# Norm roots on five token columns, and the last norm applied to token rows

## The chip, the cores and the metric

The kernel runs on one core of one Trainium2 chip. The metric is the device time of one execution in microseconds (us), the median of several runs; for the kernel before that is 1846.52 (three runs, 1846.22 to 1851.64). The engines are PE (TensorE, matrix products; "PEld" is its weight load), DVE (VectorE), ACT (ScalarE), POOL (GpSimd) and SP (SyncE, which here only issues DMAs). The clock of PE has two levels, 1.2 and 2.4 GHz; in the rows 0.50 is the lower and 1.00 the upper, and a value between them is a mean over a stretch that holds both.

## The reference

One inference step of a two-layer decoder trunk for 512 prompt tokens and 8 sample tokens, 1024 features. Every layer has two halves, each of which starts with a root-mean-square norm modulated by a conditioning vector, and the trunk ends in a fifth norm. What is computed at each norm:

```python
def _rmsnorm(x, g):
    xf = x.astype(jnp.float32)
    y = xf * lax.rsqrt(jnp.mean(xf * xf, axis=-1, keepdims=True) + EPS)
    return (y * g.astype(jnp.float32)).astype(x.dtype)
```

The modulated norm then takes `y * (1 + scale) + shift`, with scale and shift from one product of the conditioning vector with a large weight matrix ("ada"). Around the norms stand attention with a paged cache, a convolution and a feed-forward in layer 0, and retention and a feed-forward in layer 1.

## The kernel before

The activations X lie feature-major: 128 partitions, 8 feature tiles, 520 token columns (8 samples, then 512 prompt tokens). All projections are streamed as 244 blocks of weights through four slots; ACT splits each block into a high part (w_hi), DVE makes the low part (w_lo), and PE computes three products of high and low parts for each of 8 feature tiles (k) and two halves of 260 columns. H_hi and H_lo are the high and low parts of a normed, modulated X.

The five norms (i = 0 to 4) all have the same steps. ACT squares the eight feature tiles, POOL adds seven of them into sqa (L2431). PE (`norm`, L785 to L807) multiplies sqa and the last square by a stationary 128x128 matrix whose entries are all 1/1024 (L791), so that the mean of the squares of each token stands on all 128 partitions. DVE adds EPS (L1825, two operations of 128x260) and takes the reciprocal over 128x520 (L1828), ACT the root over 128x520 (rstd). DVE then makes scaled (L1848), the product of X, a coefficient and rstd, and with ACT's H_hi the part H_lo (L1865), for k = 0 to 7. PE's first products after a norm (`first_pair`, L839) take one k at a time as it becomes ready.

While DVE and ACT work on the root, PE does other work in program order: at norms 1 and 2 two groups of ada products from the slots `spare` (L718, 16 records each), at norm 3 two groups that turn ada rows into columns (L748, 8 records each), and then "idle" products whose result nobody reads (L807; 8, 8, 12 and 16 of them at norms 1 to 4). At norm 0 four early ada groups follow at once. Their eight half loads of 1 MB share four slots: SP issues halves 4 to 7 (L2548) only when PE has used the slot before, and the first four blocks of weights (L2541) stand behind them in SP's queue.

PSUM results other than the projections go through "jobs": four banks (Jp), used in an order written out by hand in `psum_jobs`, each emptied by ACT ("A") or DVE ("D"). `open_job` waits until the job four places earlier has been emptied.

A product in fp32 shows in the trace as two records, a transpose as one. The last norm: PE, DVE and ACT make rstd as above, DVE multiplies X by the weight g and rstd (YT, L2407, 8 operations), PE turns YT in 40 transposes of 128x128 (L712) into token rows, ACT and DVE copy them out of PSUM (yo), and SP issues ten stores (L596).

Of the kernel before, what the change touches and what calls it, by code (L numbers as in the profile page):

```python
# [99 lines left out]
IDLE_PRODUCTS = (0, 8, 8, 12, 16)  # L100
# [77 lines left out]
def psum_jobs():  # L178
# [5 lines left out]
    def norm(i):  # L184
        return [(("ss", i, 0), "D"), (("ss", i, 1), "D")]
# [52 lines left out]
    for g in range(ADA_EVEN, ADA_LATE, 2):  # L238
        jobs += norm(1) if g == ADA_EVEN else norm(2) if g == ADA_NORM else []
        jobs += [(("adr", g), "A"), (("adr", g + 1), "A"), (("ada", g), "D"), (("ada", g + 1), "D")]  # L240
# [31 lines left out]
    jobs += norm(3) + [(("ada", g), "D") for g in (ADA_LATE, ADA_LATE + 1)] + norm(4)  # L272
    for f in range(2):
        jobs += [(("y", tb, f), "D" if tb % 2 and f else "A") for tb in range(TB)] + [(("ys", f), "A")]
# [50 lines left out]
def build(nc, A):  # L325
# [208 lines left out]

    at[0] = g_at
    YT = sb("YT", [P, KD, T])
    yo = sb("yo", [P, 10, 512])
    assert at[0] <= free_at

    ctx = ExitStack()  # L540
    with ctx:
# [43 lines left out]
        osum_ready, y_ready = sem("osum_ready"), sem("y_ready")  # L585
        pair_dve = sem("pair_dve")
# [112 lines left out]
        def _(pe):  # L699
# [32 lines left out]

            def ada_pair(g0):

                for g in (g0, g0 + 1):
                    bank = open_job(("adr", g))
                    for half in range(2):
                        x = 2 * (g % 2) + half
                        pe.wait_ge(spare_loaded[x], 16 * ((g0 - ADA_EVEN) // 2 + 1))
                        mm = ada_half(bank, half, spare[:, x])  # L740
                    close(mm)
# [43 lines left out]
            def norm(i):  # L785

                pe.wait_ge(sq_used, (KD - 2) * (i + 1))
                banks = [open_job(("ss", i, c)) for c in range(2)]

                def mean(c, src, **kw):  # L790
                    return pe.matmul(banks[c][:, 0:CH], con[:, C_MEAN:C_MEAN + 1].broadcast_to((P, P)),  # L791
                                     src[:, c * CH:(c + 1) * CH], **kw)

                for c in range(2):
                    mean(c, sqa, start=True, stop=False)
                pe.wait_ge(sq_ready, KD * (i + 1))
                for c in range(2):
                    close(mean(c, sq[:, 1, :], start=False, stop=True))
# [6 lines left out]
                if i > 0:  # L805
                    for r in range(IDLE_PRODUCTS[i]):
                        pe.matmul(Gp[r % 2][:, 1, 0:CH], ident, con[:, C_COS:C_COS + CH], start=True, stop=True)  # L807
# [42 lines left out]
            def run(name, n0, bodies, kt, hi, lo, engine, first=None, between=None):  # L850
# [304 lines left out]

            def ffn(layer, i):
                norm(i)
                for t, ((_, kt), (n0, n1)) in enumerate(zip(THIRDS, ffn_starts(layer))):
                    pair = ADA_EVEN + 4 * t
                    run(("gu", layer, t), n0, kt // 2, KD, H_hi, H_lo, "gu", first=(h_ready, KD * i) if t == 0 else None)  # L1160
                    if layer == 0:
# [4 lines left out]
                        first=(g_ready, G_FFN[layer] + sum(x for _, x in THIRDS[:t])))  # L1166
# [170 lines left out]
            for f in range(2):  # L1337
                pe.wait_ge(y_ready, 4 * f + 4)
                for b in range(TB):
                    bank = open_job(("y", b, f))  # L1340
                    for k in range(4):
                        mm = turn(bank[:, k * P:(k + 1) * P], YT[:, 4 * f + k, NB + b * P:NB + (b + 1) * P])
                    close(mm)
                bank = open_job(("ys", f))
                for k in range(4):
                    mm = turn(bank[0:NB, k * P:(k + 1) * P], YT[:, 4 * f + k, 0:NB])
                close(mm)
# [3 lines left out]
        def _(act):  # L1351
# [26 lines left out]
            def squares(i):  # L1378
                for k in range(KD):
                    if i == 0:  # L1380
                        wait_emptied(act, "xs")
                    else:
                        act.wait_ge(x_ready, X_BEFORE[i] + k + 1)
                    if k >= 2:
                        act.wait_ge(sq_used, (KD - 2) * i + max(1, k - 2))
                    elif i > 0:
                        wait_emptied(act, ("ss", i - 1, 1))
# [379 lines left out]
            for f in range(2):  # L1767
                for b in range(TB + 1):
                    name = ("y", b, f) if b < TB else ("ys", f)
                    if jobs.emptied(name)[0] == "A":  # L1770
                        part = P if b < TB else NB
                        wait_job(act, name)
                        n.up(nc.scalar.activation(yo[0:part, 5 * f + b, :], Jp[jobs.bank(name)][0:part, :], ACT.Copy),
                             emptied["A"])
# [3 lines left out]
        def _(dve):  # L1778
# [43 lines left out]
            def rstd_parts(i):  # L1822

                for c in range(2):
                    n.up(v.tensor_scalar(rstd[:, c * CH:(c + 1) * CH], bank_of(("ss", i, c))[:, 0:CH],  # L1825
                                         EPS, None, ALU.add), emptied["D"])
                n.own(emptied["D"])
                n.up(v.reciprocal(rstd[:], rstd[:]), var_ready)  # L1828

            def modulate(i):  # L1830
# [10 lines left out]
                dve.wait_ge(rstd_ready, i + 1)  # L1841

                def scale(k):
                    if k >= 2:
# [3 lines left out]
                    n.up(v.scalar_tensor_tensor(scaled[:, k % 2, NB:T], X[:, k, NB:T], coef[:, k, 0:1],  # L1848
                                                rstd[:, NB:T], ALU.mult, ALU.mult), scaled_ready)
# [3 lines left out]
                if i == 0:  # L1853
# [4 lines left out]
                                     rstd[:, 0:NB].unsqueeze(1).broadcast_to((P, KD, NB)), ALU.mult))  # L1858
# [3 lines left out]
                for k in range(KD):  # L1862
# [5 lines left out]
                    if k + 2 < KD:  # L1868
                        scale(k + 2)

# [17 lines left out]
            rstd_parts(0)  # L1888
# [6 lines left out]

            dve.wait_ge(lf_act, 1)
# [261 lines left out]
            def ffn(layer, i):  # L2158
                rstd_parts(i)
                modulate(i)  # L2160
                if layer == 1:
                    ada_mod(ADA_LATE)
# [3 lines left out]
                for t, ((_, kt), (n0, n1)) in enumerate(zip(THIRDS, ffn_starts(layer))):  # L2166
# [34 lines left out]
                    for q in range(KD):  # L2201
                        lo(n1 + q + 2)
                        update(q, n1 + q, mod_at(layer, 5))
                    if layer == 0 and t < 2:
# [201 lines left out]
            for k in range(KD):  # L2406
                n.up(v.scalar_tensor_tensor(YT[:, k, :], X[:, k, :], vec[:, V_FING + k:V_FING + k + 1], rstd[:],  # L2407
                                            ALU.mult, ALU.mult), y_ready)
            for b in range(1, TB, 2):
                n.up(v.tensor_copy(yo[:, 5 + b, :], bank_of(("y", b, 1))[:, :]), emptied["D"])  # L2410
# [3 lines left out]
        def _(pool):  # L2414
# [5 lines left out]
            def sum_squares(i):  # L2420

                for k in range(1, KD - 1):
                    pool.wait_ge(sq_ready, KD * i + k + 1)
                    if k == 1:
                        if i > 0:
                            wait_emptied(pool, ("ss", i - 1, 1))
# [93 lines left out]
            sum_squares(4)  # L2520


        @block.sync
        def _(sp):
# [130 lines left out]
            ffn(1)  # L2655
            for f in range(2):
                cols = slice(f * 512, (f + 1) * 512)
                for b in range(TB):
                    wait_emptied(sp, ("y", b, f))
                    store(sp, A["y_prompt"][0, b * P:(b + 1) * P, cols], yo[:, 5 * f + b, :])  # L2660
                wait_emptied(sp, ("ys", f))
                store(sp, A["y_sample"][:, 0, cols], yo[0:NB, 5 * f + TB, :])
# [63 lines left out]
```

## Time and profile before

| | us |
|---|---|
| median of three runs | 1846.52 |
| time of the profiled execution | 1845.63 |
| its span (first to last instruction) | 1843.80 |
| PE busy | 1737.0 (94%) |
| DVE busy | 869.4 (47%) |
| ACT busy | 578.5 (31%) |
| POOL busy | 214.4 (12%) |
| mean granted clock of PE | 0.958 |
| chain that ended last | PE 84%, DVE 5%, POOL 4%, ACT 3%, DMA 1% |

Shares of the chain and of busy time are means over the whole span. PE is nearly always at work, and what a change of a norm can move is the short stretch at that norm, so the rows below are taken stretch by stretch. Times in rows are from the start of the span; "idle before" names what released an instruction that had to wait; "x16" is a number of instructions that stand in one row.

### The profile page before, as it was taken

To read this page: it belongs to the slowest core of one execution; us is meant where nothing else is said; L and a number is where in the kernel's file an instruction comes from. 1 tells how busy PE (TensorE), PEld (TensorE's weight loads), DVE (VectorE), ACT (ScalarE), POOL (GpSimd) and SP (SyncE) were. 2 spreads that over 40 slices of the span, in tenths; PEclk is the share of its full clock that TensorE was granted. 3 is DMA by queue.
4 is the path that set the end of the run, shared out by engine and by line. 5 is a ranking of instruction groups with operands and counts; after the bars stand their busy time and mean duration, and the time that the engine had idled before them with its cause. 6 is when DMAs were issued, how large, how long until landed. Compare 5 with 4: busy or idle time off the path is not lost.

```text
span 1843.8 us, 32152 instructions
## 1 busy us (share of the span) xinstructions
PE 1737.0 (94%) x13014; PEld 1543.0 (84%) x13014; DVE 869.4 (47%) x1529; ACT 578.5 (31%) x847; POOL 214.4 (12%) x229
## 2 busy tenths in 40 slices
PE   5899968988999999999999999999998999999998
PEld 3889733557999999997988878798677999999998
DVE  3599657526323233334516546366474533233235
ACT  2332333413421222222334434334323432222223
POOL 1000377202000000001001201102111000000001
PEclk7899876889999999999999999999999999999999
DMA  8454475766335435422323715237643133233321
GB/s 301 154 168 149 121 218 171 207 197 219 102 92 182 162 94 180 164 79 78 92 86 91 224 58 189 91 109 218 228 149 92 58 91 103 81 91 93 90 72 55
DMA packets 288328, 248.90 MB, mean 135 GB/s; under 512 B 9256, under 2 KB 240072, under 8 KB 288207
## 3 DMA queue, kind: packets, MB, share of 16 engines
q1 hardware_dynamic: 265300, 178.17, 32.2%
q0 software_dynamic: 15824, 58.99, 9.2%
q10 hardware_dynamic: 7091, 10.16, 1.6%
q8 instruction: 80, 1.31, 0.3%
q14 instruction: 33, 0.27, 0.1%
HBM read 224.05 MB, written 23.70 MB: 134 GB/s over the span
## 4 chain that ended last, share of the span: by engine, by line
PE 84%; DVE 5%; POOL 4%; ACT 3%; issue 3%; DMA 1%; ACTq 1%; POOLq 0%; DVEq 0%
PE product L824 64%; PE product L839 5%; PE job L1322 2%; POOL sqa L2431 2%; PE job L718 2%; PE job L1305 1%; PE job L712 1%; PE job L748 1%; PE job L1297 1%; POOL prod_a L2462 1%; PE job L1004 1%; PE job L1196 1%; PE job L1216 1%; PE job L791 1%; PE job L1071 1%
## 5 line engine op out<-in xcount | busy, mean ns | idle before, releaser
L824 PE MATMUL product<-H_hi,w_lo 128*128 128x260 f32 x2368 | 674.8, 285 | 4.1 <-ACT gate L1355 3.7
L824 PE MATMUL product<-H_lo,w_hi 128*128 128x260 f32 x2368 | 669.3, 283 | 0.0
L824 PE MATMUL product<-H_hi,w_hi 128*128 128x260 f32 x2368 | 668.8, 282 | 0.0
L824 PEld LDWEIGHTS product<-H_hi,w_lo 128*128 128x128 f32 x2368 | 446.2, 188 | 17.5 <-issue 12.6
L824 PEld LDWEIGHTS product<-H_hi,w_hi 128*128 128x128 f32 x2368 | 446.8, 189 | 0.0
L824 PEld LDWEIGHTS product<-H_lo,w_hi 128*128 128x128 f32 x2368 | 446.6, 189 | 0.2
L1798 DVE TENSOR_TENSOR w_lo<-raw,w_hi 128x1024 fp32r<-128x1024 f32 (+2 forms) x244 | 278.1, 1140 | 175.3 <-ACT w_hi L1355 174.4
L1355 ACT ACTIVATE w_hi<-raw 128x1024 fp32r<-128x1024 f32 (+2 forms) x244 | 237.9, 982 | 211.2 <-PE product L824 158.7
L824 PE MATMUL product<-G_hi,w_lo 128*128 128x260 f32 x912 | 261.2, 286 | 4.6 <-DVE X L1883 2.5
L824 PE MATMUL product<-G_lo,w_hi 128*128 128x260 f32 x912 | 259.0, 284 | 0.0
L824 PE MATMUL product<-G_hi,w_hi 128*128 128x260 f32 x912 | 258.7, 284 | 0.0
L2183 DVE TENSOR_TENSOR full<-gate,product 128x520 f32<-128x520 f32 x44 | 30.6, 696 | 329.2 <-PE product L824 327.5
L824 PEld LDWEIGHTS product<-G_hi,w_lo 128*128 128x128 f32 x912 | 173.2, 190 | 12.1 <-issue 12.1
L824 PEld LDWEIGHTS product<-G_hi,w_hi 128*128 128x128 f32 x912 | 173.3, 190 | 0.0
L824 PEld LDWEIGHTS product<-G_lo,w_hi 128*128 128x128 f32 x912 | 173.3, 190 | 0.0
L1880 DVE TENSOR_TENSOR upd_s<-product,mod 128x8 f32<-128x8 f32 x80 | 13.3, 166 | 199.2 <-PE product L824 153.2
L1355 ACT ACTIVATE G_hi<-full 128x520 f32 (+1 forms) x44 | 28.1, 639 | 208.3 <-DVE full L2183 208.3
L1920 DVE SCALAR_TENSOR_TENSOR CV<-UP,vec,CV 128x512 f32<-128x512 f32 x120 | 80.9, 744 | 0.1
L1355 ACT ACTIVATE gate<-product 128x520 f32<-128x520 f32 x48 | 29.0, 605 | 154.0 <-PE product L824 153.9
L2431 POOL TENSOR_TENSOR sqa<-sq 128x520 f32<-128x520 f32 x5 | 6.5, 1295 | 557.3 <-ACT sq L1355 557.3
L2467 POOL DMA_DIRECT2D spare<-in_ada_w x24 | 18.0, 754 | 343.7 <-PE job L718 301.4
L839 PE MATMUL product<-G_hi,w_lo 128*128 128x260 f32 x176 | 50.2, 285 | 3.6 <-DVE w_lo L1798 3.6
(341 smaller groups left out, 2168.0 us busy)
## 6 DMA issues: line engine op xcount, KB each, us to landing
spare<-in_ada_w POOLq DMA_DIRECT2D x24, 1024.0 KB, 9.6
raw<-in_w_in_odd SPq DMA_DIRECT2D x48, 512.0 KB, 3.8
raw<-in_w_ffn_gate SPq DMA_DIRECT2D x44, 512.0 KB, 4.0
raw<-in_w_ffn_up SPq DMA_DIRECT2D x44, 512.0 KB, 3.7
kp<-in_cache_k SPq DMA_DIRECT2D x64, 256.0 KB, 2.9
raw<-in_w_ffn_down SPq DMA_DIRECT2D x32, 512.0 KB, 4.3
st<-in_state_ret POOLq DMA_DIRECT2D x28, 512.0 KB, 4.4
out_ret_sample<-st POOLq DMA_DIRECT2D x28, 512.0 KB, 4.9
```

Of the source, the lines that this page charges most:

```text
L712: return pe.transpose(out, src, ident[0:n, 0:n])
L718: mm = pe.matmul(bank[QD * q:QD * q + QD, :], cT[:, 4 * half + q, :], weights[:, q, :], start=half == 0, stop=half == 1)
L748: mm = pe.matmul(bank[:, j * 10:(j + 1) * 10], ada_rows(g)[:, j * P:(j + 1) * P], con[:, C_ALL:C_ALL + 10], start=True, stop=True)
L791: return pe.matmul(banks[c][:, 0:CH], con[:, C_MEAN:C_MEAN + 1].broadcast_to((P, P)), src[:, c * CH:(c + 1) * CH], **kw)
L824: mm = pe.matmul(Gp[slot][:, c, 0:CH], w[:, j, k, :], x[:, (first + k) % KD, cols], start=k == 0 and p == 0, stop=k == kt - 1 and p == 2)
L839: mm = pe.matmul(Gp[j][:, c, 0:CH], w[:, j, k, :], x[:, k, c * CH:(c + 1) * CH], start=k == 0 and p == 0, stop=k == kt - 1 and p == 2)
L1322: mm = pe.matmul(bank[:, j * P:L], RVN[:, j, e * P:(e + 1) * P], AD[:, j, 0:L - j * P], start=j == 0, stop=j == TB - 1)
L1355: return nc.scalar.activation(out, in_, func, **kw)
L1798: v.tensor_tensor(w_lo[:, j, 0:kt, :], raw[:, j, 0:kt, :], w_hi[:, j, 0:kt, :].bitcast(f32), ALU.subtract).then_inc(lo_ready, 1)
L1920: o = v.scalar_tensor_tensor(CV[:, t, NB:T], UP[:, t, w:w + L], cw, CV[:, t, NB:T], ALU.mult, ALU.add)
L2183: v.tensor_tensor(dst.rearrange("p (c n) -> p c n", c=2), up.rearrange("p (c n) -> p c n", c=2), Gp[1][:, :, 0:CH], ALU.mult).then_inc(slo ...
L2431: n.up(v.tensor_tensor(sqa[:], a, sq[:, k % 2, :], ALU.add), sq_used)
```

## The change

The mean now goes the other way round: a stretch of 128 token columns of sqa (or of the last square) is the stationary operand, and the vector of 1/1024 the moving one, with one column. The result is one number for each token, in five columns of 128 partitions: column 0 for samples, 1 to 4 for the prompt. Add, reciprocal and root run on 128x5. At norms 0 to 3, PE then waits for the root and sends it back by products with the identity: four of 128 columns and one of 8 columns, in two more jobs; scaled on DVE reads them from PSUM, at norm 0 after a copy into SBUF. Between mean and root stands one of the two ada groups of norms 1 to 3, behind the root the other. The idle products go, but for three at norm 3.

At the last norm, DVE multiplies X by g inside the last run of products (YT, one operation for each feature tile), PE does 16 of the transposes between the sixth and the seventh product of that run (`first_rows`), and ACT copies them out between its squares. After the mean, PE does the other 24 transposes. The root is applied to token rows, where it is one number for each partition: by ACT's scale as it empties a bank, by DVE as it empties one, and by DVE and POOL to the rows that lie already in SBUF. The ten stores follow in a new order.

```diff
-IDLE_PRODUCTS = (0, 8, 8, 12, 16)
+IDLE_PRODUCTS = (0, 0, 0, 3, 0)
...
     def norm(i):
-        return [(("ss", i, 0), "D"), (("ss", i, 1), "D")]
+        filler = {1: [(("adr", ADA_EVEN), "A")], 2: [(("adr", ADA_NORM), "A")], 3: [(("ada", ADA_LATE), "D")]}.get(i, [])
+        return [(("ss", i, 0), "D")] + filler + ([(("ss", i, c), "D") for c in (1, 2)] if i < 4 else [])
...
             def norm(i):
 
                 pe.wait_ge(sq_used, (KD - 2) * (i + 1))
...
+                bank = open_job(("ss", i, 0))
+
+                def mean(src, last):
+                    for j in range(TB + 1):
+                        c0 = NB + (j - 1) * P if j else 0
+                        mm = pe.matmul(bank[:, j:j + 1], src[:, c0:c0 + P], con[:, C_MEAN:C_MEAN + 1],
+                                       start=not last and j == 0, stop=last and j == TB)
+                    return mm
+
+                mean(sqa, False)
                 pe.wait_ge(sq_ready, KD * (i + 1))
...
+                close(mean(sq[:, 1, :], True))
+                if i == 4:
+                    return
                 if i in (1, 2):
-                    ada_pair(ADA_EVEN if i == 1 else ADA_NORM)
+                    ada_spare(ADA_EVEN if i == 1 else ADA_NORM, ADA_EVEN if i == 1 else ADA_NORM)
                 elif i == 3:
-                    turn_pair(ADA_LATE)
...
+                    ada_turn(ADA_LATE)
+                pe.wait_ge(rstd_ready, i + 1)
+                bank = open_job(("ss", i, 1))
+                for j in range(TB):
+                    mm = pe.matmul(bank[:, j * P:(j + 1) * P], rstd[:, 1 + j:2 + j].broadcast_to((P, P)), ident,
+                                   start=True, stop=True)
+                close(mm)
+                bank = open_job(("ss", i, 2))
+                close(pe.matmul(bank[:, 0:NB], rstd[0:NB, 0:1].broadcast_to((NB, P)), ident[0:NB, 0:NB],
+                                start=True, stop=True))
+                if i in (1, 2):
+                    g = ADA_EVEN if i == 1 else ADA_NORM
+                    ada_spare(g + 1, g)
+                elif i == 3:
+                    ada_turn(ADA_LATE + 1)
+                for r in range(IDLE_PRODUCTS[i]):
+                    pe.matmul(Gp[r % 2][:, 1, 0:CH], ident, con[:, C_COS:C_COS + CH], start=True, stop=True)
...
+                if late:
+                    body(1, range(0, 2))
+                    late()
+                    body(1, range(2, 4))
+                    return
...
+            def first_rows():
+                pe.wait_ge(y_ready, 4)
+                for b in range(TB):
+                    rows_out(0, b)
...
                     n.up(f(sq[:, k % 2, :], X[:, k, :], ACT.Square), sq_ready)
+                    if i == 4 and k == 5:
+                        for b in range(TB):
+                            wait_job(act, ("y", b, 0))
+                            n.up(f(yo[0][:, b, :], Jp[jobs.bank(("y", b, 0))][:, :], ACT.Copy), emptied["A"])
                 act.wait_ge(var_ready, i + 1)
-                n.up(f(rstd[:], rstd[:], ACT.Sqrt), rstd_ready)
+                n.up(f(rstd[:, 0:TB + 1], rstd[:, 0:TB + 1], ACT.Sqrt), rstd_ready)
...
+                    o = v.scalar_tensor_tensor(scaled[:, k % 2, NB:T], prompt_root, coef[:, k, 0:1],
+                                               X[:, k, NB:T], ALU.mult, ALU.mult)
...
+                if i > 0:
+                    n.own(scaled_ready)
+                    for r in range(2):
+                        n.up(v.memset(upd_s[:, r, 0:1], 0.0), emptied["D"])
...
+                for b in (0, 2):
+                    w = yo[0][:, b, :]
+                    n.up(v.tensor_scalar(w, w, rstd[:, b + 1:b + 2], 1.0, ALU.mult, ALU.mult), y_pool)
```

## Rows read from the trace of the kernel before

**Rows 1.** Page, first line: the span

```profile
span 1843.8 us, 32152 instructions
```

**Rows 2.** Chain that ended last, norm 0: start us, us, what

```profile
27.50 2.92 PE job L791 x8
30.42 3.62 PE job L718 x32
...
34.05 11.87 DMA early_c<-in_ada_w
```

**Rows 3.** Timeline of SP, norm 0: start us, us, engine, line

```profile
31.48 1.23 SPq L2548 DMA_DIRECT2D early_a<-in_ada_w  x2
```

**Rows 4.** Windows: us; busy PE, PEld, DVE, ACT, POOL; clock; DMA share; GB/s

```profile
40.00:42.00 2.00, 2.00 (x13) 0.28 (x5) 0.00 (x0) 0.00 (x0) 0.00 (x0) 0.50 1.05 397
444.00:446.00 2.00, 2.00 (x11) 0.64 (x13) 1.30 (x3) 0.00 (x0) 0.00 (x0) 0.56 0.00 0
169.00:170.00 1.00, 1.00 (x7) 1.00 (x7) 0.97 (x4) 0.00 (x0) 0.00 (x0) 0.65 0.18 53
```

**Rows 5.** Timeline of PE at norms 1, 2 and 3

```profile
441.21 2.10 PE L791 MATMUL job<-sqa,con 128*128 128x260 f32 x4 [6.23 <-POOL sqa L2431]
...
444.98 4.01 PE L718 MATMUL job<-spare,cT 128*32 128x512 f32 x32
...
467.33 0.36 PE L824 MATMUL product<-H_hi,w_lo 128*128 128x260 f32 x1 [2.31 <-ACT gate L1355]
...
863.70 2.10 PE L791 MATMUL job<-sqa,con 128*128 128x260 f32 x4 [3.74 <-POOL sqa L2431]
...
887.79 0.39 PE L824 MATMUL product<-H_hi,w_lo 128*128 128x260 f32 x1 [0.33 <-DVE w_lo L1798]
...
1425.61 2.10 PE L791 MATMUL job<-sqa,con 128*128 128x260 f32 x4 [6.21 <-POOL sqa L2431]
...
1429.04 1.85 PE L748 MATMUL job<-con,RVN 128*128 128x10 f32 x16
...
1450.58 0.36 PE L824 MATMUL product<-H_hi,w_lo 128*128 128x260 f32 x1 [1.43 <-ACT gate L1355]
```

**Rows 6.** Timeline of DVE at norms 1, 2 and 3

```profile
445.55 3.40 DVE L1828 RECIPROCAL rstd<-rstd 128x520 f32<-128x520 f32 x1
...
449.76 1.41 DVE L1848 SCALAR_TENSOR_TENSOR scaled<-X,coef,rstd 128x512 f32<-128x512 f32 x2 [0.45 <-ACT rstd L1355]
...
872.21 1.41 DVE L1848 SCALAR_TENSOR_TENSOR scaled<-X,coef,rstd 128x512 f32<-128x512 f32 x2 [0.43 <-ACT rstd L1355]
...
1433.88 1.42 DVE L1848 SCALAR_TENSOR_TENSOR scaled<-X,coef,rstd 128x512 f32<-128x512 f32 x2 [0.42 <-ACT rstd L1355]
```

**Rows 7.** Chain that ended last, tail: start us, us, what

```profile
1825.80 0.65 ACT sq L1355
...
1832.24 5.47 DVE YT L2407 x8
...
1837.75 2.42 PE job L712 x20
```

**Rows 8.** Timeline of SP, tail

```profile
1836.39 1.85 SPq L596 DMA_DIRECT2D out_y_prompt<-yo  x4
```

**Rows 9.** Timeline of PE at norm 0

```profile
38.35 3.64 PE L718 MATMUL job<-early_a,cT 128*32 128x512 f32 x16
...
47.83 3.59 PE L748 MATMUL job<-con,rows_early 128*128 128x10 f32 x16
```

**Rows 10.** Groups by shape, DVE and ACT: busy, mean ns

```profile
L2008 DVE RECIPROCAL ri<-rs 128x1 f32<-128x1 f32 x32 | 4.5, 151 | 0.1
...
L1355 ACT ACTIVATE small<-con 128x1 f32<-128x1 f32 x2 | 0.3, 194 | 0.0
```

**Rows 11.** Timeline of DVE, tail

```profile
1825.21 0.48 DVE L1883 SCALAR_TENSOR_TENSOR X<-product,mod,X 128x260 f32<-128x260 f32 x1
```

**Rows 12.** Chain that ended last, around 166 us

```profile
165.91 2.13 PE job L923 x20
```

More of the change, by code:

```diff
@@ L239, in psum_jobs @@
         jobs += norm(1) if g == ADA_EVEN else norm(2) if g == ADA_NORM else []
-        jobs += [(("adr", g), "A"), (("adr", g + 1), "A"), (("ada", g), "D"), (("ada", g + 1), "D")]
+        jobs += [(("adr", g), "A")] if g not in (ADA_EVEN, ADA_NORM) else []
+        jobs += [(("adr", g + 1), "A"), (("ada", g), "D"), (("ada", g + 1), "D")]
     for h in range(RH + 1):
@@ L271, in psum_jobs @@
     jobs += [(("adr", g), "A") for g in (ADA_LATE, ADA_LATE + 1)]
-    jobs += norm(3) + [(("ada", g), "D") for g in (ADA_LATE, ADA_LATE + 1)] + norm(4)
-    for f in range(2):
-        jobs += [(("y", tb, f), "D" if tb % 2 and f else "A") for tb in range(TB)] + [(("ys", f), "A")]
+    jobs += norm(3) + [(("ada", ADA_LATE + 1), "D")] + [(("y", b, 0), "A") for b in range(TB)] + norm(4)
+    jobs += [(("ys", 0), "A")] + [(("y", b, 1), "D" if b % 2 else "A") for b in range(TB)] + [(("ys", 1), "A")]
     return jobs
@@ L533, in build @@
     RSQ = sb("RSQ", [P, 4, T])
+    at[0] = h_at
+    YT = sb("YT", [P, KD, T])
+    yo_0 = sb("yo_0", [P, TB + 1, 512])
+    assert at[0] <= free_at
     at[0] = g_at
-    YT = sb("YT", [P, KD, T])
-    yo = sb("yo", [P, 10, 512])
-    assert at[0] <= free_at
+    yo_1 = sb("yo_1", [P, TB + 1, 512])
+    assert at[0] <= h_at
+    yo = (yo_0, yo_1)
     ctx = ExitStack()
@@ L585, in build @@
         osum_ready, y_ready = sem("osum_ready"), sem("y_ready")
+        y_dve, y_pool = sem("y_dve"), sem("y_pool")
         pair_dve = sem("pair_dve")
@@ L731, in ada_rows_early, with ada_spare @@
                 close(mm)
-            def ada_pair(g0):
[L735 to L741, printed above, removed]
+            def ada_spare(g, g0):
+                bank = open_job(("adr", g))
+                for half in range(2):
+                    x = 2 * (g % 2) + half
+                    pe.wait_ge(spare_loaded[x], 16 * ((g0 - ADA_EVEN) // 2 + 1))
+                    mm = ada_half(bank, half, spare[:, x])
+                close(mm)
+            def ada_pair(g0):
+                ada_spare(g0, g0)
+                ada_spare(g0 + 1, g0)
             def ada_turn(g):
@@ L787, in norm @@
                 pe.wait_ge(sq_used, (KD - 2) * (i + 1))
[L788 to L795, printed above, removed]
+                bank = open_job(("ss", i, 0))
[5 more added lines that the diff above has]
+                    return mm
@@ L805, in norm @@
-                if i > 0:
-                    for r in range(IDLE_PRODUCTS[i]):
-                        pe.matmul(Gp[r % 2][:, 1, 0:CH], ident, con[:, C_COS:C_COS + CH], start=True, stop=True)
+                    ada_turn(ADA_LATE)
[4 more added lines that the diff above has]
+                                   start=True, stop=True)
@@ L848, in slots_free, with run @@
                     pe.wait_ge(slot_dve, base_d)
-            def run(name, n0, bodies, kt, hi, lo, engine, first=None, between=None):
+            def run(name, n0, bodies, kt, hi, lo, engine, first=None, between=None, late=None):
                 base_a, base_d = runs[name]
@@ L1154, in _, with rows_out @@
             run("out_even", N_OUT_EVEN + KD, 2, 4, G_hi, G_lo, "D")
+            def rows_out(f, b):
+                bank = open_job(("y", b, f) if b < TB else ("ys", f))
+                part, c0 = (P, NB + b * P) if b < TB else (NB, 0)
+                for k in range(4):
+                    mm = turn(bank[0:part, k * P:(k + 1) * P], YT[:, 4 * f + k, c0:c0 + part])
+                close(mm)
+            def first_rows():
+                pe.wait_ge(y_ready, 4)
+                for b in range(TB):
+                    rows_out(0, b)
             def ffn(layer, i):
@@ L1165, in ffn @@
                     run(("dn", layer, t), n1, 2, kt, G_hi, G_lo, "D",
-                        first=(g_ready, G_FFN[layer] + sum(x for _, x in THIRDS[:t])))
+                        first=(g_ready, G_FFN[layer] + sum(x for _, x in THIRDS[:t])),
+                        late=first_rows if layer == 1 and t == 2 else None)
                     if layer == 0 and t < 2:
@@ L1336, in _ @@
             norm(4)
[L1337 to L1347, printed above, removed]
+            rows_out(0, TB)
+            pe.wait_ge(y_ready, KD)
+            for b in range(TB + 1):
+                rows_out(1, b)
         @block.scalar
@@ L1766, in _ @@
             squares(4)
[L1767 to L1774, printed above, removed]
+            n.own(rstd_ready)
+            for name, part, col, dst in ([(("ys", 0), NB, 0, yo[0][0:NB, TB, :])]
+                                         + [(("y", b, 1), P, b + 1, yo[1][:, b, :]) for b in (0, 2)]
+                                         + [(("ys", 1), NB, 0, yo[1][0:NB, TB, :])]):
+                wait_job(act, name)
+                n.up(f(dst, Jp[jobs.bank(name)][0:part, :], ACT.Copy, scale=rstd[0:part, col:col + 1]), emptied["A"])
         @block.vector
@@ L1822, in rstd_parts, with root_rows @@
             def rstd_parts(i):
-                for c in range(2):
-                    n.up(v.tensor_scalar(rstd[:, c * CH:(c + 1) * CH], bank_of(("ss", i, c))[:, 0:CH],
-                                         EPS, None, ALU.add), emptied["D"])
+                roots = rstd[:, 0:TB + 1]
+                n.up(v.tensor_scalar(roots, bank_of(("ss", i, 0))[:, 0:TB + 1], EPS, None, ALU.add), emptied["D"])
                 n.own(emptied["D"])
-                n.up(v.reciprocal(rstd[:], rstd[:]), var_ready)
+                n.up(v.reciprocal(roots, roots), var_ready)
+                if i == 3:
+                    ada_mod(ADA_LATE)
+            def root_rows(i):
+                if i == 0:
+                    return rstd[:, NB:T], rstd[:, 0:NB]
+                return bank_of(("ss", i, 1))[:, :], bank_of(("ss", i, 2))[:, 0:NB]
             def modulate(i):
@@ L1847, in scale @@
                         n.own(h_ready)
-                    n.up(v.scalar_tensor_tensor(scaled[:, k % 2, NB:T], X[:, k, NB:T], coef[:, k, 0:1],
-                                                rstd[:, NB:T], ALU.mult, ALU.mult), scaled_ready)
+                    o = v.scalar_tensor_tensor(scaled[:, k % 2, NB:T], prompt_root, coef[:, k, 0:1],
+                                               X[:, k, NB:T], ALU.mult, ALU.mult)
+                    n.up(o, scaled_ready)
                 scale(0)
@@ L1894, in ada_mod @@
                                      ALU.add), emptied["D"])
+            rstd_parts(0)
+            n.up(v.tensor_copy(rstd[:, NB:T], bank_of(("ss", 0, 1))[:, :]), emptied["D"])
+            n.up(v.tensor_copy(rstd[:, 0:NB], bank_of(("ss", 0, 2))[:, 0:NB]), emptied["D"])
+            n.own(emptied["D"])
             dve.wait_ge(lf_act, 1)
@@ L2203, in ffn @@
                         update(q, n1 + q, mod_at(layer, 5))
+                        if layer == 1 and t == 2:
+                            n.own(x_ready)
+                            n.up(v.tensor_scalar(YT[:, q, :], X[:, q, :], vec[:, V_FING + q:V_FING + q + 1], None,
+                                                 ALU.mult), y_ready)
                     if layer == 0 and t < 2:
@@ L2405, in _ @@
             dve.wait_ge(rstd_ready, 5)
[L2406 to L2410, printed above, removed]
+            for b in (1, 3):
+                n.up(v.tensor_scalar(yo[1][:, b, :], bank_of(("y", b, 1))[:, :], rstd[:, b + 1:b + 2], None, ALU.mult),
+                     emptied["D"])
+                wait_emptied(dve, ("y", b, 0))
+                n.up(v.tensor_scalar(yo[0][:, b, :], yo[0][:, b, :], rstd[:, b + 1:b + 2], None, ALU.mult), y_dve)
         @block.gpsimd
@@ L2655, in _, with store_rows, store_samples @@
             ffn(1)
-            for f in range(2):
[L2657 to L2662, printed above, removed]
+            def store_rows(f, b):
+                store(sp, A["y_prompt"][0, b * P:(b + 1) * P, f * 512:(f + 1) * 512], yo[f][:, b, :])
+            def store_samples(f):
+                wait_emptied(sp, ("ys", f))
+                store(sp, A["y_sample"][:, 0, f * 512:(f + 1) * 512], yo[f][0:NB, TB, :])
+            for i, b in enumerate((0, 2)):
+                sp.wait_ge(y_pool, i + 1)
+                store_rows(0, b)
+                wait_emptied(sp, ("y", b, 1))
+                store_rows(1, b)
+                wait_emptied(sp, ("y", b + 1, 1))
+                store_rows(1, b + 1)
+                sp.wait_ge(y_dve, i + 1)
+                store_rows(0, b + 1)
+            for f in range(2):
+                store_samples(f)
             for s in {s.name: s for s in outs}.values():
```

15 lines of the change are left out of this document (7 added, 8 removed).

## The prediction

> **What bounds the kernel now.** I read the page first: its span is 1843.8 us [rows 1], the execution's own time 1845.63, so 1.83 lie outside the span; the median of the runs shown, 1846.52, is 0.89 above that execution. TensorE (PE) is busy nearly throughout, so the change can only act where PE waits: at the five norms and behind the last product. Next I followed the chain of waits through each of the five, and read the timelines of PE, DVE and SP beside it, and last the granted clock of the same stretches.
>
> At norm 0 the chain runs through the mean products (L791, 2.92 us), then the four early ada groups (L718, 3.62), and then through a load: early_c is issued at 34.05, when the last of those products frees its slot, and takes 11.87 us [rows 2]. The reader should see that the norm's own root is not in that chain. Its start sets when SP may issue the second set of early halves, the first of them at 31.48 [rows 3]. From there DMA is full, at some 400 GB/s [rows 4], until early_c lands at 45.92.
>
> At norms 1, 2 and 3 the time from the first mean product to scaled(0) on DVE is 8.55, 8.51 and 8.27 us (449.76 less 441.21, 872.21 less 863.70, 1433.88 less 1425.61) [rows 5, 6]; 3.40 of each is the reciprocal over 520 columns. What follows scaled(0) is a chain over DVE, ACT and PE; at norm 1 the third product waits 2.31 us for ACT's gate, at norm 3 1.43, at norm 2 hardly at all (0.33, for w_lo) [rows 5]. So PE has slack behind norms 1 and 3, none behind norm 2, but a later scaled(0) comes through at all three.
>
> In the tail the last square starts at 1825.80, the rows YT take 5.47 us on DVE from 1832.24 [rows 7], the first store is issued at 1836.39 [rows 8], and the end comes 7.41 us after it.
>
> **The mean products.** 8 records of 260 columns become 20 records of one column, each with its own load of 128 columns of stationary weights. The nearest record is L748: 16 records with such a load and 10 columns took 1.85 us at full clock [rows 5], 0.116 each, and 3.59 us at half clock [rows 9], 0.224 each. Before norm 1 PE has sat idle 6.23 us [rows 5] and the granted clock is 0.5 (1.2 GHz of 2.4) until about 445.8: the 2 us from 444 show a mean of 0.56 [rows 4]. So the 20 records cost 4.49 at half clock, 2.32 at full; the eight wide ones took 3.77 (441.21 to 444.98 [rows 5]), 0.47 each. I take 4.49, because the clock was low when the old mean products began, and those were wide.
>
> The Trainium skill ("TensorE: Matmul & The Clock Gate", section "LDWEIGHTS (loading the stationary operand)") prices a weight load by its columns alone, about 107 ns for 128, with no word on the clock. By that the 20 would cost 2.1 us. The two L748 rows agree with it at full clock and not at half, where the load takes twice as long; the measurement decides.
>
> **The root.** Add, reciprocal and root on five columns: the reciprocal of one column took 0.151 us, an ACT operation on one column 0.194 [rows 10]; with an add of about 0.15 and three hand-overs some 0.7 us, where reciprocal and root alone took 4.21 (445.55 to 449.76 [rows 6]). Bounds are 0.5 and 1.0. At norms 1 to 3 it hides behind the half of the ada work that stands between; at norm 0 nothing covers it.
>
> **The way back through PSUM.** Ten records (four identity products of 128 columns, one for the samples): 1.16 at full clock, 2.25 at half. DVE reads its root from PSUM afterwards. An operation of the same form with a PSUM source took 0.48 us for 260 columns [rows 11], scaled 0.7 for 512 from SBUF (1.41 for two [rows 6]): 0.9 at worst by columns, at best the same, and I price it at nothing, since 0.2 more in each would come to 1.6 a norm, a cost that no row bears out. The two memsets stand behind the last H_lo, where DVE waits anyway.
>
> **Norms 1 and 2.** PE now runs in order: means 4.49, 16 L718 records (3.64 at half clock [rows 9], about 2.0 at full: 32 took 4.01 [rows 5]), then the way back, then scaled(0). All at half clock that is 4.49 + 3.64 + 2.25 + 0.1 = 10.5. If the clock has risen before the way back it is 9.4. At norm 1 it rose some 4.6 us after the first wide product; here the first wide ones are the L718 records, so it should rise near the way back. I take 10.1: norm 1 **+1.5**, norm 2 **+1.6**; bounds -3.0 (full clock throughout: 2.32 + 2.0 + 1.16 + 0.1 = 5.6) and +2.0 for norm 1. At norm 2, without slack, it may reach +3.3, if the 16 other L718 records and the first wide products also run at half clock.
>
> **Norm 3.** 4.49, then 8 L748 records (half of 3.59: 1.80), the way back 2.25 and 0.1: scaled(0) after 8.65, so +0.4. Behind it PE still has 8 records (1.80) and three idle products (six wide records at 0.47, 2.83): 4.63 us, where H_lo(0) needs, as I estimate, some 3.0 behind the start of scaled(0) (two of these, 1.42 [rows 6], six smaller operations). The first product is some 1.6 further behind, and the slack of 1.43 takes nearly all. **+0.7**; bounds -3.7 (2.32 + 0.93 + 1.16 + 0.1 = 4.5 for 8.27) and +1.4.
>
> **Norm 0.** PE stands in front of the first ada group until the root has gone back: 27.50 + 4.49 + 0.7 + 2.25 = 34.95, where it was 30.42. The first half costs 16 records' half, 1.8 instead of 1.0, so the first new early half is issued near 36.9 instead of 31.48: +5.4. SP's raw loads stand behind the early halves in its queue, so they move as well. If the load stream keeps its shape, all that follows moves by 5.4; if the later raw loads leave the early halves all of the 400 GB/s, four halves of 1 MB need 10.5 us of stream where 14.4 passed from the first issue to the last landing; with some 2 before bytes flow (an estimate) they land at 49.4, +3.4. I take the middle, **+4.5**; the low bound is +2 (clock risen early).
>
> **Tail.** 16 transposes enter the last run: 20 took 2.42 [rows 7], so +1.94, and they are exposed, since PE sets the pace there. The last square then starts at 1827.74, takes 0.65, the ten records 1.16, the root 0.6: 1830.2. One scaling of a row block (about 0.7) and the first store can go at 1830.9 to 1831.1, 5.3 earlier; the stores then need their 7.41. Should the clock fall in the tail, 24 transposes at twice their time take 5.8 us, to 1836.5, and with half of the 7.41 behind them the end would be at 1840.2: -3.6. I take **-4.9**.
>
> Sum: 4.5 + 1.5 + 1.6 + 0.7 - 4.9 = +3.4. The profiled time goes to 1849.0, the median to **1849.9**. This kernel's measurement tells about 0.3%, 5.5 us, from no change.
>
> **Rivals.** (A) The sum above, chance 0.40.
>
> (B) Faster: the clock is full by the end of the mean products, as the weight loads keep PE occupied. Then norms 1 and 2 are 4.49 + 2.0 + 1.16 + 0.1 = 7.75 (-0.8 each), norm 3 6.7 (-1.6), norm 0 +3, tail -5.3: -5.5, 1841.0; with the clock full from their start -3, -3, -3.7, +2 and -5.3: -13.0, 1833.5. Middle 1838. Against it: behind 20 products of 8 columns with full loads [rows 12] the clock fell although PE was busy all the time, 1.00 of 1 us with a mean clock of 0.65 [rows 4], and at norm 0 the clock stayed at 0.50 from 40 to 42 with PE busy for all 2.00 us by such records [rows 4, 9]. For it: at norm 1 it rose within the ada records. It decides if the clock is full when the way back starts. Chance 0.25.
>
> (C) Slower: the clock stays low into the wide products of each norm. Norm 0 +5.4, norm 1 +2.0, norm 2 +3.3, norm 3 +1.4, tail -4.3: +7.8, 1854.3. For it: no idle products stand any more at norms 1 and 2, and at norm 0 the products began at half clock. It decides if the first product after a norm starts at 0.5. Chance 0.20.
>
> (D) The shift of norm 0 is swallowed by a later wait on something that did not move (the attention stretch waits for loads and POOL): +3.4 - 4.5 = -1.1, 1845.4. Chance 0.15.
>
> **Range and chances.** Of A 0.34 lies within 0.3% and 0.06 above; of B 0.21 is faster; of C 0.17 slower; D is nearly all within. That gives faster 0.23, same 0.53, slower 0.24. The range goes from the middle of B to just above C, 1838 to 1855, and leaves out about 0.19; A's own range is 1846 to 1853.
>
> **What would show it.** In the new trace: 20 records at the mean line in about 4.5 us at clock 0.5 (2.3 refutes A); early halves issued near 36.9; scaled(0) 10.1 after the first mean record at norms 1 and 2; first store near 1831 plus the shift, the end 7.4 behind. I am wrong if the clock rises during one-column products, if SP's early loads do not start later, or if the stores wait for evictions and not for the root.

## The result, and the profile after

The changed kernel took 1850.92 us (median of 20 runs, 1846.68 to 1856.99), the kernel before 1846.8 (20 runs, 1842.14 to 1851.64). The ratio is 1.0024, with a 95% interval of 1.0014 to 1.0035: a quarter of a per cent slower. The runs of either kernel spread over some 10 us, so differences below are read from ratios for whole kernels, and from stages of one profiled execution for single steps.

```profile
span 1849.0 us, 32200 instructions
```

The page of the changed kernel gives a span 5.2 us longer than that of before [rows 1]. To see where, the two traces are cut at the same events: the first mean product of each norm, the start of the third block of products behind it (the first two are `first_pair`), and the end.

| stage, us | before | changed | difference |
|---|---|---|---|
| norm 0, first mean to third product | 44.27 | 47.73 | +3.46 |
| layer 0 up to norm 1 | 369.44 | 369.32 | -0.12 |
| norm 1, first mean to third product | 26.12 | 26.96 | +0.84 |
| feed-forward of layer 0 | 396.36 | 398.81 | +2.45 |
| norm 2 | 24.09 | 25.37 | +1.28 |
| retention | 537.82 | 537.70 | -0.12 |
| norm 3 | 24.97 | 27.19 | +2.22 |
| feed-forward of layer 1, up to the last mean | 373.97 | 374.90 | +0.93 |
| last mean to the end | 19.25 | 13.19 | -6.06 |

With 0.3 more ahead of norm 0 these make the 5.2. Each column is one execution. The stage of layer 0 up to norm 1, whose own work no run here changes, takes 367.04 to 373.89 us in the nine profiles of this document, so a few us of a whole span can be chance; a stage that differs is therefore held against the other profiles below.

**Norm 0.** The timeline of PE in the changed kernel (start, duration, line, number of records, and in brackets what it waited for):

```profile
27.78 2.29 PE L802 MATMUL job<-con,sqa 128*128 128x1 f32 x10 [0.17 <-POOL sqa L2486]
29.93 2.27 PE L802 MATMUL job<-con,sq 128*128 128x1 f32 x10
32.93 2.08 PE L818 MATMUL job<-con,rstd 128*128 128x128 f32 x8 [0.72 <-ACT rstd L1390]
34.93 0.59 PE L822 MATMUL job<-con,rstd 8*128 8x8 f32 x2
35.45 3.64 PE L724 MATMUL job<-early_a,cT 128*32 128x512 f32 x16
...
46.77 1.93 PE L724 MATMUL job<-early_a,cT 128*32 128x512 f32 x8 [2.94 <-DMA early_a<-in_ada_w]
```

The two first rows are the one-column means: 20 records from 27.78 to 32.22, 0.22 us each. Then PE waits 0.72 us for the root, sends it back in 2.5, and starts the early ada groups at 35.45, where the old chain had them at 30.42 [rows 2]. SP's timeline shows what hangs on it:

```profile
37.45 2.08 SPq L2608 DMA_DIRECT2D early_a<-in_ada_w  x2
```

The first new early half is issued at 37.45, 5.97 us later than before [rows 3]. Its data are there for PE at 42.77, those of the next half at 46.77.

**Norms 1 to 3.** In the changed kernel, first the timeline of PE, then that of DVE with the first two scaled of each norm:

```profile
444.84 2.29 PE L802 MATMUL job<-con,sqa 128*128 128x1 f32 x10 [6.23 <-POOL sqa L2486]
446.99 2.27 PE L802 MATMUL job<-con,sq 128*128 128x1 f32 x10
449.20 3.52 PE L724 MATMUL job<-spare,cT 128*32 128x512 f32 x16
452.65 1.16 PE L818 MATMUL job<-con,rstd 128*128 128x128 f32 x8
...
471.80 0.36 PE L847 MATMUL product<-H_hi,w_lo 128*128 128x260 f32 x1 [2.32 <-ACT gate L1390]
...
870.61 2.29 PE L802 MATMUL job<-con,sqa 128*128 128x1 f32 x10 [3.74 <-POOL sqa L2486]
...
895.98 0.39 PE L847 MATMUL product<-H_hi,w_lo 128*128 128x260 f32 x1 [0.35 <-DVE w_lo L1835]
...
1433.68 2.30 PE L802 MATMUL job<-con,sqa 128*128 128x1 f32 x10 [6.21 <-POOL sqa L2486]
...
1439.67 2.05 PE L818 MATMUL job<-con,rstd 128*128 128x128 f32 x8
...
1443.91 2.95 PE L830 MATMUL product<-con 128*128 128x260 f32 x6
...
1460.87 0.36 PE L847 MATMUL product<-H_hi,w_lo 128*128 128x260 f32 x1 [1.44 <-ACT gate L1390]
```

```profile
454.25 1.41 DVE L1892 SCALAR_TENSOR_TENSOR scaled<-job,coef,X 128x512 f32<-128x512 f32 x2 [4.20 <-PE job L822]
...
880.41 1.41 DVE L1892 SCALAR_TENSOR_TENSOR scaled<-job,coef,X 128x512 f32<-128x512 f32 x2 [4.59 <-PE job L822]
...
1442.38 1.41 DVE L1892 SCALAR_TENSOR_TENSOR scaled<-job,coef,X 128x512 f32<-128x512 f32 x2 [1.93 <-PE job L822]
```

From the first mean record to scaled(0) it is 9.41, 9.80 and 8.70 us, where it was 8.55, 8.51 and 8.27 [rows 5, 6]. At norm 1 the means take 4.4, half of the ada work 3.5, and only the way back, at 452.65, has 1.16 for its eight records: full clock. At norm 3 these eight take 2.05: half clock. The windows over norm 3 (us; busy PE, PEld, DVE, ACT, POOL; granted clock; DMA share; GB/s):

```profile
1433.70:1439.70 6.00, 6.00 (x29) 6.00 (x29) 0.35 (x2) 0.21 (x1) 0.00 (x0) 0.50 0.00 0
1439.70:1445.70 6.00, 6.00 (x23) 5.45 (x24) 3.67 (x11) 1.38 (x2) 0.00 (x0) 0.50 0.00 0
1445.70:1449.70 4.00, 4.00 (x20) 3.73 (x19) 3.79 (x6) 1.89 (x3) 0.00 (x0) 0.57 0.00 0
```

PE is busy for all 12 us of the first two, and the clock is 0.50 throughout. Until 1443.91 that is 10.2 us of nothing but records of 1 to 128 columns. It is still 0.50 when the first products behind the norm begin, at 1446.29.

**Tail.** The timelines of ACT (the last square), PE (the last means and transposes) and SP (the stores) in the changed kernel:

```profile
1837.03 0.64 ACT L1390 ACTIVATE sq<-X 128x520 f32<-128x520 f32 x1 [3.67 <-DVE X L1935]
```

```profile
1837.71 1.80 PE L802 MATMUL job<-con,sq 128*128 128x1 f32 x10 [0.78 <-ACT sq L1390]
1839.38 5.28 PE L718 MATMUL job<-con,YT 128*8 128x128 f32 x24
```

```profile
1841.07 4.72 SPq L602 DMA_DIRECT2D out_y_prompt<-yo  x8
1845.84 1.09 SPq L602 DMA_DIRECT2D out_y_sample<-yo  x2
```

The first store comes 4.04 us behind the last square, where it was 10.59 [rows 7, 8]; the end 7.89 behind the first store, where it was 7.41. The 24 transposes took 5.28 us, 0.22 each, about twice those of [rows 7]: the granted clock is 0.50 from 1839.4 to 1844.7, so in the tail too it had fallen.

### The profile page after: what moved, and what is told of

Read it like the earlier page. It is cut to its first block, busy times and chain, and to the rows that moved or that the text cites. A ratio compares the mean times of both kernels' runs of the same rounds, so it can differ in the third digit from the quotient of the medians.

```text
span 1849.0 us, 32200 instructions
## 1 busy us (share of the span) xinstructions
PE 1741.0 (94%) x13032; PEld 1550.9 (84%) x13032; DVE 852.7 (46%) x1534; ACT 577.5 (31%) x847; POOL 216.1 (12%) x231
## 4 chain that ended last, share of the span: by engine, by line
PE 86%; DVE 4%; POOL 3%; ACT 2%; issue 2%; ACTq 1%; DMA 1%; POOLq 0%; DVEq 0%
PE product L847 64%; PE product L862 5%; PE job L724 2%; PE job L1364 2%; POOL sqa L2486 2%; PE job L718 2%; PE job L1347 1%; PE job L757 1%; PE job L1020 1%; PE job L802 1%; PE job L1339 1%; PE job L1238 1%; PE job L1099 1%; PE job L1258 1%; PE job L1032 1%
```

## The experiments

All are variants of the changed kernel; each ratio is against runs of the kernel before on the same chip, whose median moved from 1846.3 to 1848.1 between chips. `OLD` names the norms that are done as in the kernel before (wide means, root over 520 columns, its idle products), `WARM` the number of idle products in front of a norm.

**e1, the tail alone.**

```diff
+OLD = (0, 1, 2, 3)
-IDLE_PRODUCTS = (0, 0, 0, 3, 0)
+IDLE_PRODUCTS = (0, 8, 8, 12, 0)
...
             def norm(i):
+                if i in OLD:
+                    return norm_wide(i)
```

> Norms 0 to 3 as in the kernel before, only the last norm and the stores as in the changed one. Theory (terms add up): from the last square to the end the changed kernel takes 11.97 us for 18.00, and the last run grows by about 0.9 net for the 16 transposes, so 1846.8 - 5.1 = 1841.7 us. Rival (the tail gained only because the new norms left something later for it, or the transposes cost the whole gain): 1844 or more.

Measured: 1846.26 for 1848.1, ratio 0.9974 (0.9957 to 0.9991). As a share that is 4.8 us less, for the 5.1 of the sum; the time itself lies higher, because this chip was slower for both. In its profile the tail took 12.08 us from the last mean and the last feed-forward 375.87, as in the changed kernel within 1.1. The new tail is a gain by itself.

The same profile shows that a low clock at norm 3 is not of the new norms alone. Its norm 3, done as before, took 28.34 us for 24.97; the clock stayed at 0.50 through the wide means, the ten-column records and 6 us of wide idle products (the window over the last of it, columns as above):

```profile
1434.12:1441.12 7.00, 7.00 (x19) 5.75 (x20) 6.33 (x12) 2.66 (x4) 0.00 (x0) 0.50 0.00 0
```

Taken together, norms 1 to 3 as before took 75.18 (kernel before), 77.74 (e1) and 75.04 us (e3), the new ones without idle products in front 79.52 (changed kernel), 78.42 (e2) and 80.28 (e7): every new sum is above every old one, by 0.7 to 5.2.

**e2, norm 0 as before; e3, norms 1 to 3 as before.**

```diff
+OLD = (0,)          # e2
+OLD = (1, 2, 3)     # e3
```

> The changed kernel with norm 0 alone as before: wide means, the root over 520 columns, early ada groups right behind the means. Theory (the early loads wait for PE, which waits for the root): 1850.9 - 3.6 = 1847.3 us, the first new early half issued near 31.5 us instead of 37.45. Rival (the shift of norm 0 is swallowed by later waits): 1850.9, unchanged within 0.1%.

> The changed kernel with norms 1 to 3 as before, norm 0 and the tail as changed. Theory (each of the three new norms is longer, by 0.8, 1.3 and 2.2 us from mean to third product, and the clock may fall behind norm 1 for another 1.5): 1850.9 - 4.3 = 1846.6 us, down to 1844.2. Rival (the new norms are shorter in themselves, and what was lost came from norm 0 and later drift): 1851 or more.

Measured: e2 1844.9, ratio 0.9981 (0.9965 to 0.9997); e3 1847.71, ratio 0.9994 (0.998 to 1.0007). Against the changed kernel's 1.0024 that is about 8 us for norm 0 and about 5.5 for norms 1 to 3, each good to some 3.5 us. The two come to 13.5, while by e1 and the changed kernel (0.9974 and 1.0024) all four norms cost 9.2: within these errors, but the 8 is more likely too high than too low. In the profile of e2 SP issues the first new early half near its old time again,

```profile
31.80 1.23 SPq L2649 DMA_DIRECT2D early_a<-in_ada_w  x2
```

and norm 0 takes 43.75 us for 47.73. The issue time and the stage fit the theory. The old norm 0 took 44.27 (kernel before), 42.31 (e1) and 43.75 us (e2), the new one 47.73 (changed kernel), 47.82 (e3) and 49.80 (e4): it costs some 3.5 to 7.5 us, 5 in the mean.

That this is not swallowed behind norm 0 is shown by the ratio alone, not by the profile. The profiled execution of e2 is the slowest of its twelve (1851.01 us), and in it the stage of layer 0 up to norm 1 took 373.89 us, 4.6 more than in the changed kernel, so that norm 1 begins later than there (445.69 for 444.84). The longest and the shortest of this stage, e2 and e3, in windows (columns as above):

```profile
71.80:445.69 373.89, 337.76 (x2101) 251.38 (x2100) 235.63 (x475) 124.27 (x247) 109.28 (x107) 0.85 0.56 172
75.53:442.57 367.04, 328.42 (x2102) 247.41 (x2100) 235.69 (x475) 124.14 (x247) 109.30 (x107) 0.87 0.57 175
```

The same work takes longer where the mean clock is lower: over all nine profiles 367.0 to 369.8 us at 0.87 or 0.88, 370.6 to 373.2 at 0.86, 373.9 at 0.85. In e3 the three norms take 26.15, 24.09 and 24.80, as before.

**e4, the clock kept up.**

```diff
+WARM = (0, 10, 5, 10, 0)
...
+            def keep_awake(i):
+                if WARM[i]:
+                    pe.wait_ge(x_ready, X_BEFORE[i] + KD)
+                    for r in range(WARM[i]):
+                        pe.matmul(Gp[r % 2][:, 1, 0:CH], ident, con[:, C_COS:C_COS + CH], start=True, stop=True)
...
             def norm(i):
+                keep_awake(i)
                 pe.wait_ge(sq_used, (KD - 2) * (i + 1))
```

> The changed kernel with wide idle products (10, 5 and 10, results read by nobody) put in front of norms 1, 2 and 3, while PE waits for the sum of squares, so that the clock is full when the one-column means begin. Theory (half clock is what makes the new norms long): 20 mean records in 2.3 instead of 4.5 us, ada records 1.9 instead of 3.6, way back 1.2; from mean to scaled(0) 5.6 us at norms 1 and 2, 4.6 at norm 3; about -3.8, -4.2 and -5.5, 1850.9 - 13 = 1838 us. Rival (the hand-overs and the way back through PSUM cost it, whatever the clock): 1850, means still near 4.5 us or scaled(0) no earlier.

Measured: 1841.55, ratio 0.996 (0.9942 to 0.9978), 0.64% below the changed kernel. The timeline of PE at norm 1 of e4:

```profile
444.74 6.34 PE L840 MATMUL product<-con 128*128 128x260 f32 x20 [1.99 <-DVE X L1945]
450.92 1.17 PE L805 MATMUL job<-con,sqa 128*128 128x1 f32 x10
451.95 1.25 PE L805 MATMUL job<-con,sq 128*128 128x1 f32 x10
453.13 1.92 PE L726 MATMUL job<-spare,cT 128*32 128x512 f32 x16
454.99 1.16 PE L821 MATMUL job<-con,rstd 128*128 128x128 f32 x8
456.08 0.38 PE L825 MATMUL job<-con,rstd 8*128 8x8 f32 x2
```

The same 20 records take 2.2 us, the ada half 1.92, the way back 1.5, and scaled(0) starts 5.68 after the first mean, as expected. From mean to third product the three norms take 23.21, 22.97 and 21.49: together 67.67 for 79.52. Nothing else of the norm was changed, so what made them long is the clock, not the hand-overs. At norm 2 scaled(0) came after 7.41 only: the clock fell again inside the norm. The change also took away the wide idle products behind the means; no run keeps them with the new norms, so what they would have done for the clock is not shown.

**e5 and e6, the same with norm 0 as before; new norms 1 to 3 against old ones.**

```diff
+OLD = (0,)            # e5
+OLD = (0, 1, 2, 3)    # e6
+WARM = (0, 9, 5, 9, 0)
+AWAKE_0 = 7
...
             ada_turn(ADA_FIRST - 1)
+            for r in range(AWAKE_0):
+                pe.matmul(Gp[r % 2][:, 1, 0:CH], ident, con[:, C_COS:C_COS + CH], start=True, stop=True)
```

> The changed kernel with norm 0 as before, the idle products in front of norms 1 to 3 (9, 5, 9), and seven more in front of the first pair behind norm 0, where PE waits 6 us. Theory (terms add): norm 0 43.8 us from the first mean to the third product for 47.7, its first pair some 2 us shorter at full clock, norms 1 to 3 together 67.7 for 79.5: 1841.6 - 5.5 = 1836 us. Rival (the early loads or the attention stretch swallow what norm 0 gives): 1841.

> Norms 0 to 3 as in the kernel before, the tail as changed, and the same idle products in front of norms 1 to 3 and of the first pair. Theory (at full clock the new norms are shorter than the old ones, at half clock longer): wide means 1.9 instead of 3.8 us, from mean to scaled(0) 6.6, about 1 us more at norms 1 and 2 and 2 more at norm 3 than with the new norms: 4 us above the run with the new norms 1 to 3, 1840 us. Rival (the idle products are the whole gain): the same time as that run.

Measured: e5 1834.52, ratio 0.9922 (0.9895 to 0.9949); e6 1836.25, ratio 0.9938 (0.9919 to 0.9957). Both beat both kernels. The first pair behind norm 0 to the third product took 12.53 us in both, where it was 14.27. The difference between e5 and e6 is not resolved, and what I expected of it did not show: in the profiles norms 1 to 3 take 72.60 in e5 and 69.95 in e6, so here the old ones were the shorter (in e4 the new ones took 67.67). So e5 came near its 1836 in part by luck: its term of 67.7 for the three norms did not hold. The windows over norm 3 of e5, and that from the first mean to the first product at norm 3 of e6, say why:

```profile
1425.80:1428.50 2.70, 2.66 (x22) 2.66 (x22) 0.02 (x1) 0.00 (x0) 0.00 (x0) 0.88 0.00 0
1428.50:1432.70 4.20, 4.20 (x19) 3.95 (x20) 0.90 (x5) 0.21 (x1) 0.00 (x0) 0.50 0.00 0
...
1422.09:1431.70 9.61, 8.97 (x50) 7.68 (x48) 7.43 (x12) 2.02 (x3) 0.00 (x0) 1.00 0.00 0
```

In e5 the clock was full when the means began at 1425.84, fell some 2 us later, while PE did one-column records, and stayed at 0.50 through the ten-column and 128-column ones. With the wide means of e6 it stayed at 1.00 from the first mean to the first product of all three norms. In e4 and e5 together it fell within 6 us of the first mean in five of the six new norms, though at norm 3 of e4 only when scaled(0) had begun. So the rival of e6 (the idle products are the whole gain) was not excluded.

**e7, the early groups ahead of the root.**

```diff
+                if i == 0:
+                    wait_emptied(pe, "cT")
+                    for g in range(2):
+                        ada_rows_early(g)
                 pe.wait_ge(rstd_ready, i + 1)
```

> The changed kernel with one step moved: at norm 0 PE does the first two early ada groups right behind the one-column means and only then waits for the root and sends it back. Theory (PE's wait for the root holds back SP's loads): the first new early half is issued at 34.3 instead of 37.45 us, 1850.9 - 3.1 = 1847.8 us. Rival (the load stream itself sets the time): issued earlier, but norm 0 as long as in the changed kernel, 47.7 us.

Measured: 1848.53, ratio 1.0012 (0.9999 to 1.0026), 0.12% or 2.2 us below the changed kernel, with overlapping intervals. SP's timeline:

```profile
34.74 2.08 SPq L2617 DMA_DIRECT2D early_a<-in_ada_w  x2
```

The loads start 2.7 us earlier, 3.3 if reckoned from the first mean (28.39 for 27.78), and the stage is 46.33 for 47.73, so less than half of the earlier issue comes through. With the new norm 0 between 47.73 and 49.80 in three profiles, the 1.4 is no more than a hint. Behind the first new half PE waits for loads again (1.30, 0.62 and 1.47 us in its timeline). The norms 1 and 2 of this run had their clock late (scaled(0) after 10.36 and 10.60), which hides some of the gain.

## Why the prediction was right

The time came out at 1850.92, 1.0 us above the forecast. The signs and the order of the main terms hold, but that it lands so near is in part luck. The five terms come to +2.7 in the profile (3.46, 0.84, 1.28, 2.22 and -5.13) for +3.4: 2.0 less at norms 0 to 2, 1.5 more at norm 3. The +2.45 in the feed-forward of layer 0 stood in no term, and the interval of the ratio allows 2.6 to 6.5 us.

- **Means.** 4.49 was the estimate for 20 records at half clock, from ten-column records; 4.44 was measured at norm 0 and 4.4 at the others. At full clock, in e4, 2.2 for an estimate of 2.32.
- **The root.** 0.7 was estimated, 0.72 is PE's wait at norm 0. Reading it from PSUM was priced at nothing and cost nothing: two scaled of 512 columns take 1.41 us, as before.
- **Norm 0.** Issue forecast near 36.9, measured at 37.45, since norm 0 began 0.28 later and the way back took 2.5 and not 2.25; the first half ran at half clock, as forecast. The term was +4.5; the first product came 4.13 later and the third 3.7, between the bounds of 3.4 and 5.4.
- **Norms 1 and 2.** Forecast +1.5 and +1.6, measured +0.84 and +1.28. The clock rose just before the way back at norm 1 and within it at norm 2. The run e7 shows the other case, 10.4 to 10.6 us to scaled(0), the 10.5 of the sum all at half clock.
- **Norm 3.** Mis-sized: forecast +0.7, measured +2.2. To scaled(0) it was 8.70 for 8.65 forecast. The step that failed is "the slack of 1.43 takes nearly all". The first product came 3.90 behind scaled(0) instead of 3.0, and the products ran at half clock until about 1449. PE's wait for the gate is no slack for that: on ACT a table load of 1.28 stands ahead of the gate, and it starts only when the pair's products are there, here after 1.95 us of waiting for PE (the timeline of ACT in the changed kernel):

```profile
1458.83 1.28 ACT L1390 ACT_TABLE_LOAD   x1 [1.95 <-PE product L862]
1460.12 0.60 ACT L1390 ACTIVATE gate<-product 128x520 f32<-128x520 f32 x1
```

So all of PE's lateness came through, and PE's wait stayed at 1.44. Here it was rival (C) that happened, and more than its +1.4.
- **The tail.** Forecast -4.9; the profile gives -6.06 and +0.93 in the run that holds the transposes, -5.1, and e1 gives 4.8 as a share. From the third product of norm 3 to the end all eight profiles with the new tail are 4.1 to 5.7 us shorter than that of before. Its parts were off both ways: 0.93 for the 1.94 of the transposes, and 6.06 for a gain of 6.8 behind them. The first store waited longer than forecast, 4.04 for 3.3, and the transposes behind it ran at 0.50.
- **Not forecast: +2.45 in the feed-forward of layer 0.** About 1.5 of it stands right behind norm 1. PE waits there 2.3 us for the gate in both kernels. In the changed one the clock falls about 1 us behind this wait, as its windows show for PE (us; busy PE; granted clock; DMA share; GB/s):

```profile
470.80:472.80 2.00, 1.00 (x8) 1.00 0.14 40
472.80:474.80 2.00, 2.00 (x12) 0.54 0.78 230
```

In e3, whose norm 1 is that of before, it does the same (the same windows of e3),

```profile
467.72:469.72 2.00, 1.00 (x8) 1.00 0.12 37
469.72:471.72 2.00, 2.00 (x12) 0.55 0.80 234
```

and so it does in e1, e2, e5 and e6, while in the profile of before, in e4 and in e7 it stays at 1.00. Ten us behind the third product the changed kernel, e1 and e3 are 1.5 us later than the kernel before. So this fall is not of the new norms, and the profile of before was lucky to be without it. The stage took 396.36 only in the profile of before, and 397.9 to 399.6 in all eight others, in e4 and e7 too (397.92 and 398.11) without the fall: the remaining 0.9 adds up along the stage, and its cause is open. The eight have the new tail in common, and there is one profile of the kernel before, so it is not shown to be chance. All this may be why the spans differ by 5.2 and the medians by 4.1.

Rival (B) did not happen: at none of the norms 0 to 3 was the clock full when the one-column means ended. Its sign, a full clock at the start of the way back, came at norm 1, but there the means had run at 0.50 and only the ada records had stood between. One of the two readings against (B) was wrong: from 40 to 42 us PE did not run records of few columns but L718, 512 columns wide with little loading (busy PEld 0.28 of 2.00 us [rows 4, 9]), so that row says nothing on weight loads. Rival (D) is not borne out: the stage between norm 0 and norm 1 took 369.32 for 369.44, and the ratio of e2 lies well below that of the changed kernel. As this stage spreads over 6.85 us, the pair of profiles alone would not exclude it.

## What to carry to other kernels

Count records and their weight loads, and not columns alone: here 20 records with one column took 4.4 us, 8 with 260 columns 3.77, both mostly at half clock. Going from ten columns [rows 9] to one saved nothing per record at half clock, 0.224 and 0.222 us, each with a load of 128 columns.

If PE has stood idle before a short serial stretch, look at the granted clock there before counting operations. A few wide products in the idle time took 0.6% off the changed kernel, more than the whole rewriting had moved it (0.24%, the wrong way); with the norms as before, e6 against e1, they and the seven behind norm 0 took off some 0.4%.

And where a queue of loads hangs on an engine's program order, as SP's did on the early ada groups, all that is put in front of them delays the loads: here longer means, the wait for the root (0.72), the way back (2.5) and a first half at half clock, 5.97 us at the issue, of which 3.5 to 4 came through to the end of the stage.

## What the runs showed of the hardware that was not expected

In the changed kernel PE was busy without a gap for 10 us with records of 1, 10 and 128 columns and their weight loads, and the granted clock stayed at 0.50; in e5 it even fell from 1.00 during one-column records. In e1 it stayed at 0.50 as well for 13 us of busy PE at norm 3, there with wide means, ten-column records and 6 us of wide idle products. What sets the moment of the rise is open.

A wait of PE of 2.3 us behind wide products, at norm 1, was followed by a fall of the clock in six of the nine profiles and by none in three, with the same code behind it, and such a fall cost 1.5 us. The larger share of the spread of some 10 us between runs of one kernel may come from layer 0 up to norm 1: over nine profiles its time goes from 367.04 to 373.89 us, and the longer ones have the lower mean clock. What moves the clock there was not tried.
